# Low parts of the weights on VectorE in place of GpSimd, in the pair stage of a two-layer decoder step

### What is the reference?

```python
z = rms_norm(h, pre_g) @ w_in            # 2048 -> 6144, float32
u, pool_gate, q, k, v, attn_gate = jnp.split(z, EVEN_SPLITS, axis=-1)
d, pool_state = multiscale_pool(u, pool_prev, positions)
pool_out = jnp.einsum('btgc,gcd->btgd', d.reshape(...), pool_w).reshape(...) * pool_scale
q, k = partial_rope(q, positions), partial_rope(k, positions)
# two softmax maps per head: (softmax(q1 k1) - lam * softmax(q2 k2)) @ v
o = diff_attn_prompt(q, k, v, lam)       # the sample tokens: diff_attn_sample, over cached pages
o = rms_norm(o, subln_g) * (1.0 - LAMBDA_INIT)
mix = jnp.concatenate([pool_out * silu(pool_gate), o * silu(attn_gate)], axis=-1)
h = h + rms_norm(mix @ w_out, post_g)
```

### What was edited?

In the pair stage VectorE computes `wlo`, once in each of the 24 steps: in even steps first of all, in odd steps behind the evacuation of the projection (and in step 15 behind the first head's `mix_head`). GpSimd keeps the first two chunks, the key products, and all low parts of the later stages; two waits order the engines at the stage's ends.

```diff
--- before.py
+++ after.py
@@ -562,7 +562,6 @@
                         pool.wait_ge(s_qb[b % KB], 32 * g + 16 * (b // KB + 1))
                         pool.tensor_tensor(kv[b % KB][:], kv[b % KB][:], qb[b % KB][:, None, :].to_broadcast([P, NPG, 2 * P]),
                                            ALU.mult).then_inc(s_prod, 1)
-                    lo(24 * g + s + 2, (s + 2) % 4)
 
             with pool.Fori(0, PAIRS) as g:
                 pair(g)
@@ -581,6 +580,7 @@
                     pool.tensor_tensor(xlo[:, k, :], mix[:, k, :], xhi[:, k, :].bitcast(F32), ALU.subtract).then_inc(s_xp, 1)
 
             lows("out0")
+            pool.wait_ge(s_lo, 2 * N_OUT0 + 4)
             for par in range(2):
                 out_proj(1, N_OUT0, 0, par)
             with pool.Fori(1, KT // 2 - 1) as i:
@@ -1362,6 +1362,7 @@
             dve.scalar_tensor_tensor(out=lam[:, 3:4], in0=smap[:, 1:2], scalar=lam[:, 1:2], in1=smap[:, 0:1], op0=ALU.mult, op1=ALU.add)
             link(dve.memset(lam[:, 0:1], 1.0))
             dve.wait_ge(s_rstd, 1)
+            dve.wait_ge(s_lo, 4)
 
             def pair(g):
                 n0 = 12 * g
@@ -1531,7 +1532,15 @@
                     m = mix[:, HC + 2 * g:HC + 2 * g + 2, TP:T]
                     link(dve.tensor_tensor(m, m, os.rearrange("p (b h) -> p h b", h=2), ALU.mult))
 
+                def lo(s):
+
+                    c, slot = 24 * g + s + 2, (s + 2) % 4
+                    dve.wait_ge(s_hi, c + 1)
+                    dve.tensor_tensor(wlo[:, slot, :, :], wraw[:, slot % 2, :, :], whi[:, slot, :, :].bitcast(F32), ALU.subtract).then_inc(s_lo, 1)
+
                 for s in range(24):
+                    if s % 2 == 0:
+                        lo(s)
                     if s in (1, 3, 5, 7):
                         rope_start(n0 + s // 2, (qT, kT)[s // 2 % 2][s // 4])
                     if s in (2, 4, 6, 8):
@@ -1557,6 +1566,8 @@
                         evac(n0 + 8 + (s - 17) // 2, (s - 17) // 2, ub[:, (s - 17) // 2, META:].rearrange("p (a t) -> p a t", a=2))
                     if s in (21, 23):
                         evac(n0 + 10 + (s - 21) // 2, (s - 21) // 2, tz[:])
+                    if s % 2:
+                        lo(s)
                     for hb, s0 in ((0, 8), (1, 16)):
                         t = s - s0
                         if 1 <= t <= 5: probs_out(t - 1, hb)
```

### Where does the old version spend its time?

How to read it: one execution, slowest core, us unless ns; L and a number is a source line. 1 busy time by engine, 2 the same in 40 slices (tenths; PEclk the granted TensorE clock), 3 DMA queues, 4 the chain that set the end, 5 groups by cost and what they waited for, 6 DMA issues and landing times.

```text
span 2276.3 us, 40341 instructions
## 1 busy us (share of the span) xinstructions
PE 2133.8 (94%) x15341; PEld 1969.6 (87%) x15341; DVE 800.7 (35%) x1391; ACT 645.0 (28%) x1158; POOL 816.9 (36%) x369
## 2 busy tenths in 40 slices
PE   6999999999999999899979999999999999969996
PEld 5989898889888988799969977997898799759995
DVE  4354225422543254410063064225304431541004
ACT  5122212221221122312233242324323322441222
POOL 2352135313531353355454322332232233234553
PEclk8999799989998999799999999999999999979997
DMA  6534234323432343332323444254243424534222
GB/s 210 159 109 124 59 114 119 114 68 114 118 114 72 107 124 112 113 112 81 86 88 86 121 131 127 72 155 130 85 121 112 148 71 117 160 117 125 84 82 75
DMA packets 357437, 252.54 MB, mean 111 GB/s; under 512 B 15135, under 2 KB 324784, under 8 KB 356720
## 3 DMA queue, kind: packets, MB, share of 16 engines
q1 hardware_dynamic: 316364, 186.75, 28.7%
q10 hardware_dynamic: 40900, 63.41, 8.4%
HBM read 213.61 MB, written 36.96 MB: 110 GB/s over the span
## 4 chain that ended last, share of the span: by engine, by line
PE 83%; issue 5%; DVE 4%; POOL 3%; ACT 2%; DMA 2%; SPq 1%; ACTq 0%; POOLq 0%; DVEq 0%
PE proj L971 63%; PE scratch L971 12%; PE score L971 6%; PE scratch L974 2%; POOL mix L596 1%; DMA qb<-q_sample_rows 1%; POOL wlo L542 1%; DVE ek L1693 1%; POOL mix L611 1%; POOL kv L563 0%; DVE xlo L1322 0%; DVE xlo L1324 0%; PE proj L974 0%; DVE pd L1412 0%; ACT ek L850 0%
## 5 line engine op out<-in xcount | busy, mean ns | idle before, releaser
L971 PE MATMUL proj<-xhi,wlo 128*128 128x268 f32 x4128 | 1220.4, 296 | 64.4 <-DVE xlo L1322 27.8
L971 PE MATMUL proj<-xlo,whi 128*128 128x268 f32 x4128 | 1206.1, 292 | 0.0
L971 PE MATMUL proj<-xhi,whi 128*128 128x268 f32 x4128 | 1205.0, 292 | 0.0
L542 POOL TENSOR_TENSOR wlo<-wraw,whi 128x1024 fp32r<-128x1024 f32 x258 | 624.8, 2431 | 1101.1 <-ACT whi L622 1101.1
L971 PEld LDWEIGHTS proj<-xhi,wlo 128*128 128x128 f32 x4128 | 803.9, 195 | 86.4 <-issue 71.2
L971 PEld LDWEIGHTS proj<-xlo,whi 128*128 128x128 f32 x4128 | 803.0, 195 | 1.3
L971 PEld LDWEIGHTS proj<-xhi,whi 128*128 128x128 f32 x4128 | 799.3, 194 | 0.0
L622 ACT ACTIVATE whi<-wraw 128x1024 fp32r<-128x1024 f32 x258 | 264.5, 1046 | 443.1 <-PE proj L971 326.3
L1312 DVE TENSOR_TENSOR tz<-proj,rstd 128x536 f32<-128x536 f32 x72 | 51.6, 716 | 394.5 <-PE proj L971 394.0
L1603 DVE TENSOR_SCALAR mix<-proj,cols 128x536 f32 x32 | 24.8, 776 | 349.4 <-ACT te L628 177.8
L563 POOL TENSOR_TENSOR kv<-kv,qb 128x1024 f32<-128x1024 f32 x32 | 78.5, 2457 | 108.0 <-DMA qb<-q_sample_rows 60.8
(11 more groups left out here) (252 smaller groups left out, 1859.8 us busy)
## 6 DMA issues: line engine op xcount, KB each, us to landing
wraw<-in_w_in SPq DMA_DIRECT2D x192, 512.0 KB, 4.0
wraw<-in_w_out SPq DMA_DIRECT2D x64, 512.0 KB, 3.9
kv<-in_cache_k SPq DMA_DIRECT2D x128, 128.0 KB, 2.4
kv<-in_cache_v SPq DMA_DIRECT2D x128, 128.0 KB, 2.4
sst<-in_state_gla ACTq DMA_DIRECT2D x32, 512.0 KB, 4.9
out<-sst ACTq DMA_DIRECT2D x32, 512.0 KB, 3.3
hbuf<-h_residual ACTq DMA_DIRECT2D x2, 4288.0 KB, 14.0
vb<-v_sample_rows ACTq DMA_DIRECT2D x32, 256.0 KB, 5.5
```

What stands on the lines that cost most here:

```text
L542: pool.tensor_tensor(wlo[:, slot, :, 0:width], wraw[:, kc, :, 0:width], whi[:, slot, :, 0:width].bitcast(F32), ALU.subtract).then_inc(s_lo, 1)
L971: return pe.matmul(out, lhsT, rhs, start=start, stop=stop, skip_group_check=True)
```

### How long did it take before?

| what | before |
|---|---|
| median of three runs | 2283.69 us |
| the profiled execution: its time, its span | 2278.1 us, 2276.3 us |
| TensorE busy, granted clock | 2133.8 us (94%), 0.945 |
| VectorE busy | 800.7 us (35%) |
| ScalarE busy | 645.0 us (28%) |
| GpSimd busy | 816.9 us (36%) |
| of that, `wlo` (L542), 258 times | 624.8 us, 2431 ns each |
| second pair, 288 to 515 us: TensorE, VectorE, GpSimd busy | 216.90, 89.12, 76.21 of 227 us |

### What happened to the run time?

Change in run time: +0.36%.

The changed kernel takes 2290.36 us (median of 20 runs, 2278.78 to 2302.97) against 2284.14 us for 20 runs of the kernel before; the ratio of the means is 1.0036 with a 95% interval of 1.0019 to 1.0053, some 8 us. One of the 20 runs before took 2934.7 us, in a slower state of the chip, and isn't in the ratio.

The account below looks back on a forecast made before the run. TensorE was taken to bound the pair stage. A gain of 0 to 4 us against a key-sum loss of 0 to 5 us summed to about zero, giving 2283 us, range 2268 to 2298; within 0.3% had chance 0.47.

Parts of the forecast that it names:

- A loss of over 0.3%: Pair stage: VectorE, serving its list in order, blocks on a high part, softmax 3 to 4 us late per pair; about 2298; chance 0.26.
- faster low parts win nothing directly: Pair stage: TensorE waits only 0.4 us, in one wait, for GpSimd's low parts, so speeding or moving them gains nothing directly.
- the products close up and `pd` stays: Pair stage: key products fill the same 9.6 us without the low part between, so the 18.1 us `pd` wait nearly stays.
- VectorE hides the work: Pair stage: subtractions of an estimated 1.4 us, some 33 us more per pair, fall mostly where VectorE would otherwise wait.
- the key-sum term: Step 15: two key sums stand behind the new subtraction; up to 1.4 us more in each of four pairs, 0 to 5 us lost.
- 0 to 4 us of gain: Pair stage: credit in all for taking the low part out from between the key products, with `pd` ending near the same instant.

### Why was the prediction wrong?

**The main cause of the measured loss: VectorE computes the low part of step 13 too late, and SyncE's queue carries the delay to the key sums.** The load of chunk 17 (a chunk is the block of weights of one step) waits for that low part, and the fetches of cached keys 5, 6 and 7 stand behind the load in SyncE's list. The load came 5.0 us later within the second pair, the last key product 3.0 us later, and TensorE's wait for the key sums at step 16 rose from 1.0 us in one pair to 4.6 us in four. With step 13's low part alone moved ahead of the evacuation of the projection tile (VectorE's reading of the finished tile), the ratio to the kernel before was 1.0003 (0.9985 to 1.0021) and the wait 1.4 us. With VectorE left as it was and the fetches put ahead of that load, the wait was 1.3 us, and the ratio 1.0023 against 1.0052 for the unaltered change on the same chip. With all low parts on GpSimd, as before, and only that of step 13 made to wait for the evacuation, TensorE waited 12.7 us for the key sums and the ratio was 1.0110.

**The time forecast: no change, 2283 us, range 2268 to 2298.** The kernel took 2290.36 us, inside the range, but the forecast was no change and it became 0.36% slower. A loss of over 0.3% had been given a chance of 0.26, by another way: VectorE blocked on a high part, and the softmax 3 to 4 us late in every pair. That did not come; the wait for `pd` grew by 1.6 us in all.

**Right: faster low parts win nothing directly.** TensorE had waited 0.4 us for them; after the change that wait is gone and nothing came of it.

**Right: the products close up and `pd` stays.** With the low part out from between them, four key products ran back to back for 9.55 us, and TensorE waited 19.7 us for `pd`, the combined softmax map (18.1 us before). Even a VectorE scaling of two columns took 1.91 us, and ended as the first product did. The Trainium skill, "SBUF — State Buffer", section "Who interferes with whom", says that a VectorE instruction in a two-port mode, or with two inputs in SBUF (the engines' on-chip memory), contends with GpSimd reads, and that whichever issues first holds the shared ports for its whole instruction while the other fully blocks. The trace agrees: four VectorE operations, two scalings and two with both inputs in SBUF, ended within 0.6 us of the ends of four products, and a reciprocal between them took 0.17 us in the middle of a product.

**Right but for size: VectorE hides the work.** The estimate was 1.4 us for each subtraction; it took 1.22 us. VectorE did stand 14.9 us in all before them for a high part. TensorE's list names no wait for a low part any more; beside the key sums it waited 1.6 us more for `pd` and 0.5 us more for `pdT`, VectorE's copy of the transposed map.

**The step that failed: the key-sum term.** The prediction put the loss at the subtraction ahead of the key sums in step 15, 0 to 5 us (four times its 1.4 us is 5.6), and set 0 to 4 us of gain against it, "the sum is about zero". The place was wrong: with step 13's low part moved ahead, and with the fetches put first, step 15's subtraction stood where the change put it, and 1.4 and 1.3 us of the wait were left, where the kernel before had 1.0 us. What had been missed is that a low part is also a permission: it frees a weight buffer, SyncE's next load waits for that, and the key fetches wait behind the load. The prediction asked only whether the low part comes in time for its own matmuls, a chunk or two later, and it did. The size of the wait (3.6 us more) lay within its 0 to 5 us, by luck, since it came another way. The gain set against it was nothing (`pd` cost 1.6 us more), and the time lost (1.0036 of 2284, some 8 us) is more than the added wait: in the profiles the pair stage is 7.2 us longer, 4.5 us of it without work and 2.7 us of slower matmuls, a term that the prediction did not have.

**What stays open.** With the fetches first the ratio was still 1.0023 (1.0008 to 1.0038) though the wait was nearly back to what it had been (1.3 against 1.0 us); moving the low part itself left 1.0003. The intervals overlap, so whether the rest is a second effect wasn't settled. The load of chunk 17, which the reordering made later, is no direct one: TensorE's list there has no wait for a low part. In the one profile with the fetches first 6.8 of the 10.4 us that the pair stage is longer are slower matmuls and 2.7 us the wait for `pd`; what lowers the clock there was not tested.

### What carries over to other kernels?

Before an operation moves to another engine, list what waits for its semaphore besides its reader: here a DMA queue did, and its list, in order, carried the delay to transfers that have nothing to do with the weights. An engine that was idle and took the work at once is not replaced by one that takes it when its list comes to it, even if each operation takes half as long there. Within a list, put what releases a buffer ahead of what waits for the next event: here one line moved up in one of 24 steps brought the ratio back to 1.0003 (0.9985 to 1.0021).

### What did the runs show of the hardware that was not expected?

A wait of TensorE can go with a loss longer than itself. In the kernel before with only GpSimd's low part of step 13 made to wait for the tile's evacuation, TensorE's waits for the key sums and for `pd` grew by 14 us (12.7 and 20.5 us against 1.0 and 18.1) and the time by 28 us (2311.92 against 2284.01 us). From the first to the last evacuation of the pair stage it has (start and end, length, then busy time of TensorE, its weight loads, VectorE, ScalarE and GpSimd, granted clock, DMA share, GB/s):

```profile
50.69:981.85 931.16, 878.31 (x6044) 811.51 (x6043) 358.06 (x709) 200.82 (x370) 307.20 (x126) 0.91 0.36 106
```

Against 903.10 us before, with 865.50 us of work for the same 6044 matmuls, that is 15.2 us more without work and 12.8 us more of work. Two windows of the second pair, from the evacuation behind chunk 15 to that behind chunk 17 and on to chunk 19 show a part of it, in the same columns, before:

```profile
395.70:410.78 15.08, 15.08 (x115) 14.18 (x113) 9.72 (x14) 6.21 (x12) 7.31 (x4) 1.00 0.34 101
410.78:430.82 20.04, 20.04 (x130) 17.78 (x130) 8.46 (x28) 5.48 (x14) 5.36 (x3) 0.91 0.54 162
```

and with that wait:

```profile
404.06:424.24 20.18, 16.80 (x115) 15.32 (x113) 9.75 (x14) 6.43 (x12) 11.36 (x6) 0.92 0.38 111
424.24:444.62 20.38, 20.08 (x130) 17.74 (x130) 10.47 (x28) 5.26 (x13) 4.65 (x3) 0.92 0.54 156
```

In the first window 3.38 us are idle, and the same 115 matmuls take 16.80 and not 15.08 us, at a granted clock of 0.92 in place of 1.00. So with 3.4 us without work came 1.7 us of slower work, and it is so in all four pairs: 15.02 to 15.48 us at 1.00 before, 16.75 to 16.89 us at 0.91 or 0.92 with the wait. That the wait lowers the clock is read from this and not tested by itself. In the changed kernel the same window of the second pair has 1.4 us without work and stayed at 1.00. A mean of 0.92 is a stretch at the lower of the two levels (1.2 GHz) within a window mostly at the higher (2.4 GHz).

The clock also falls, and moves a pair's length, where no wait is longer: the second window before is busy throughout and yet at 0.91. These are windows from the evacuation behind chunk 21 to that behind chunk 23 in the changed kernel, in the second and the third pair:

```profile
464.80:497.55 32.75, 32.55 (x199) 31.37 (x199) 11.63 (x31) 4.69 (x7) 0.00 (x0) 0.74 0.19 53
698.38:729.49 31.11, 30.91 (x199) 29.73 (x198) 13.18 (x35) 4.69 (x7) 0.00 (x0) 0.78 0.24 67
```

The same 199 matmuls, with 0.2 us without work in each, stand 1.6 us apart at 0.74 and 0.78; in the kernel before the same stretch took 32.33 us in the first pair and 29.11 us in the second. Such swings make one profile against another a poor measure of a change of 8 us (these two differ by 13.8 us); the waits and the ratios over many runs carry the verdict.
